# Attention slots with a projection between scores and values, and four smaller moves of work in a two-layer mixer

**Profiler page.** One profiled execution on the slowest core, in us unless ns is written; L12 is line 12 of the kernel. 1 busy time (PEld: TensorE's weight loads), 2 busy tenths in 40 slices (PEclk: granted clock), 3 DMA queues, 4 the chain that ended last, 5 costly groups with the idle time before them and its releaser, 6 DMA issues.

```text
span 1109.8 us, 19806 instructions
## 1 busy us (share of the span) xinstructions
PE 1061.7 (96%) x7652; PEld 922.0 (83%) x7660; DVE 708.3 (64%) x1530; ACT 479.3 (43%) x1080; POOL 356.3 (32%) x213
## 2 busy tenths in 40 slices
PE   8999999999979999999999999999997999999996
PEld 5786895888768898899999779588886888889996
DVE  2838997564898677355373899846589733325526
ACT  3535446343434434523363544544343444443331
POOL 1445543030123222344624453303012222233450
PEclk9999999998999999999999999999899999999998
DMA  9554222211133544214725122221113321212342
GB/s 357 218 152 135 77 76 62 77 39 39 50 107 132 169 134 152 91 63 147 237 87 152 39 76 77 62 76 40 39 39 113 124 70 46 69 58 77 124 153 81
DMA packets 36669, 114.20 MB, mean 103 GB/s; under 512 B 5592, under 2 KB 8248, under 8 KB 35680
## 3 DMA queue, kind: packets, MB, share of 16 engines
q1 hardware_dynamic: 35264, 110.43, 30.3%
q10 hardware_dynamic: 1312, 2.51, 0.6%
HBM read 105.80 MB, written 7.12 MB: 102 GB/s over the span
## 4 chain that ended last, share of the span: by engine, by line
PE 79%; DVE 11%; ACT 4%; issue 3%; POOL 1%; DMA 1%; SPq 1%; DVEq 0%; ACTq 0%
PE pj L776 18%; PE pj L778 18%; PE pj L777 18%; PE po L1104 4%; PE turned L1076 3%; PE ps L1049 3%; PE ps L1016 2%; PE pj L974 2%; DVE squares L1821 1%; PE pj L948 1%; DVE top L1681 1%; DMA bias_p<-in_wts 1%; DVE oa_s L1703 1%; DVE wide L1703 1%; PE pj L959 1%
## 5 line engine op out<-in xcount | busy, mean ns | idle before, releaser
L776 PE MATMUL pj<-h_hi,w_hi 128*128 128x272 f32 (+1 forms) x1528 | 456.3, 299 | 1.9 <-POOL w_lo L2014 1.5
L778 PE MATMUL pj<-h_lo,w_hi 128*128 128x272 f32 (+1 forms) x1528 | 448.0, 293 | 0.0
L777 PE MATMUL pj<-h_hi,w_lo 128*128 128x272 f32 (+1 forms) x1528 | 446.3, 292 | 0.0
L2014 POOL TENSOR_TENSOR w_lo<-ring,w_hi 128x1024 fp32r<-128x1024 f32 x99 | 245.2, 2477 | 509.3 <-ACT w_hi L1192 509.3
L776 PEld LDWEIGHTS pj<-h_hi,w_hi 128*128 128x128 f32 x1528 | 291.4, 191 | 12.6 <-issue 9.2
L777 PEld LDWEIGHTS pj<-h_hi,w_lo 128*128 128x128 f32 x1528 | 291.6, 191 | 0.3
L778 PEld LDWEIGHTS pj<-h_lo,w_hi 128*128 128x128 f32 x1528 | 290.5, 190 | 0.1
L1192 ACT ACTIVATE w_hi<-ring 128x1024 fp32r<-128x1024 f32 x99 | 105.0, 1061 | 75.8 <-PE pj L778 57.4
L1821 DVE CUSTOM_DVE_ANT_0 squares<-ring,silu_c 128x1024 f32<-128x1024 f32 x64 | 94.6, 1479 | 8.9 <-DMA ring<-in_wts 7.5
L1779 DVE TENSOR_SCALAR probs<-probs,inv 128x128 f32<-128x128 f32 (+4 forms) x136 | 77.8, 572 | 4.8
L2050 POOL TENSOR_TENSOR logit<-logit 128x272 f32<-128x272 f32 x32 | 30.6, 956 | 149.3 <-ACT logit L1279 149.3
(11 more groups left out here) (289 smaller groups left out, 1667.3 us busy)
## 6 DMA issues: line engine op xcount, KB each, us to landing
ring<-in_wts SPq DMA_DIRECT2D x150, 512.0 KB, 3.6
wide<-in_xT SPq DMA_DIRECT2D x4, 1088.0 KB, 7.4
wide<-in_wts SPq DMA_DIRECT2D x6, 512.0 KB, 15.1
ring<-in_wts SPq DMA_DIRECT2D x6, 384.0 KB, 3.0
x_between<-wide ACTq DMA_DIRECT2D x8, 272.0 KB, 2.3
wide<-x_between SPq DMA_DIRECT2D x2, 1088.0 KB, 5.5
bias_p<-in_wts SPq DMA_DIRECT2D x4, 512.0 KB, 13.2
bias_p<-bias_rows SPq DMA_DIRECT2D x1, 2048.0 KB, 8.3
```

The lines of the kernel that those rows point to most:

```text
L776: pe.matmul(out, hi, h_hi[:, k, cols], start=(k == first), stop=False)
L777: pe.matmul(out, lo, h_hi[:, k, cols], start=False, stop=False)
L778: return pe.matmul(out, hi, h_lo[:, k, cols], start=False, stop=(k == stop))
L2014: pool.tensor_tensor(lo, w(splits[n]), hi.bitcast(F32), ALU.subtract).then_inc(s_wlo, 1)
```

**Old kernel.**

- median of 3 runs: 1110.79 us (1109.14 to 1112.08)
- the profiled execution: 1111.59 us, its span 1109.8 us
- TensorE matmul busy: 1061.7 us (96%)
- VectorE busy: 708.3 us (64%)
- ScalarE busy: 479.3 us (43%)
- GpSimd busy: 356.3 us (32%)
- mean granted TensorE clock: 0.979
- chain that ended last: PE 79%, DVE 11%, ACT 4%, issue 3%
- the same chain, from 296 to 334 us only: issue 20.9%, DVE squares L1821 18.4%, DVE kr L1682 7.9%, DVE probs L1779 7.4%, PE po L1104 7.1%

**Task.**

```python
shift, scale, gate = jnp.split(jax.nn.silu(c) @ w_ada + b_ada, 3, axis=-1)
h = rmsnorm(x, g_norm) * (1 + scale[:, None]) + shift[:, None]
z = h @ w_in
cq, ckv, kr, ga, qb, kb, vb, qi, ki, wi, gb, ma, mb = jnp.split(z, split_idx, axis=-1)
q = (rmsnorm(cq, g_qnorm) @ w_uq).reshape(B, T, MLA_HEADS, NOPE_DIM + ROPE_DIM)
ckv = rmsnorm(ckv, g_kvnorm)
kr = rope(kr, pos)
...
# latent attention: kn, va = ckv @ w_ukv per head
s = (jnp.einsum('bqhn,bshn->bhqs', q_nope, k_nope)
     + jnp.einsum('bqhr,bsr->bhqs', q_rope, k_rope)).astype(jnp.float32) * MLA_SCALE
p = jax.nn.softmax(jnp.where(chunk_visible(qpos, kpos), s, -jnp.inf), axis=-1)
oa = jnp.einsum('bhqs,bshv->bqhv', p, v)
...
ya = (oa * jax.nn.silu(ga)) @ w_oa
yb = (ob * jax.nn.silu(gb)) @ w_ob
m = jax.nn.sigmoid(ma) * ya + jax.nn.sigmoid(mb) * yb
x = x + gate[:, None] * (m @ w_out)
```

**Change tried.** Five things differ. The order inside a slot: the first projection of the slot stands between the scores and the values of two slots ago, on TensorE and on ScalarE; a second one stays at the end. The "ada" tiles: none in the four slots ahead of the first dp slot any more, and two in every second dp slot instead of every fourth (one in the others). The sums of squares for the norms of ckv and cq stand among the projections instead of behind them. The eight copies of the rotary key into `k_mla` stand among ScalarE's copies of ckv and cq instead of ahead of those of "uk". The product of `apply_sample_values` takes two heads in one matmul of 64 columns instead of one head in 32.

```diff
@@ -156,7 +156,7 @@
 def ada_places(layer):
 
     first = attention_slots().index([("dp", 0, 0), ("dp", 4, 0)])
-    where = list(range(first - 4, first)) + [first + d for d in range(2 * NH) for _ in range(2 if d % 4 == 1 else 1)]
+    where = [first + d for d in range(2 * NH) for _ in range(1 + d % 2)]
     places = {}
     for n, j in zip(ada_tiles(layer), where):
         places.setdefault(j, []).append(n)
@@ -583,7 +583,7 @@
         per_layer = {
             s_par: 64, s_cache: 112, s_raw: 2, s_swp: 1, s_wtn: 1, s_vb: 2, s_vbf: 2, s_vtn: 2, s_gahi: 8, s_galo: 4, s_galo1: 4,
             s_gbhi: 8, s_gblo: 8, s_mhi: 16, s_mlo: 16, s_xsq: 16, s_xsum: 14, s_xst: 2, s_xrt: 2, s_iq: 4, s_kx: 2,
-            s_kxc: 1, s_kr8: 1, s_wi: 1, s_isc: 32, s_irl: 32, s_iac: 32, s_sel: 4, s_gin: 32, s_gad: 16, s_gat: 16, s_lat: 10,
+            s_kxc: 1, s_kr8: NH, s_wi: 1, s_isc: 32, s_irl: 32, s_iac: 32, s_sel: 4, s_gin: 32, s_gad: 16, s_gat: 16, s_lat: 10,
             s_lsq: 5, s_lst: 5, s_lrt: 2, s_lno: 2, s_ctc: 1, s_kv: 8, s_qn: 8, s_qrw: 4, s_qsw: 4, s_qr: 4, s_qap: 2, s_qac: 2,
             s_sco: NS, s_max: NS, s_exp: NS, s_pro: NS, s_ptt: NS, s_ptc: NS, s_pv: NS, s_oat: 1, s_oev: uses, s_qkb: 10,
             s_mth: 32, s_m: 16, s_xup: 16, s_gch: 3, s_kio: 16, s_xld[0]: 16, s_xld[1]: 16}
@@ -912,13 +912,8 @@
                     pe.wait_ge(s_irl, at(s_irl, len(isteps)))
                     pe.transpose(pt[0][0:TS, 0:P], raw_v[:, TP:NT], ident[:, :]).then_inc(s_vtn, 1)
 
-                    for kind, n in (("ckv", 2), ("cq", 3)):
-                        for t in range(n):
-                            for b in range(2):
-                                project((kind, t, b))
-
-                    pe.wait_ge(s_irl, at(s_irl, len(isteps)))
-                    for n in range(5):
+                    def sum_squares(n):
+
                         pe.wait_ge(s_lsq, at(s_lsq, n + 1))
                         for b in range(2):
                             out = ps[:, b, 0:HF] if n < 2 else pt[b][:, 0:HF]
@@ -926,9 +921,22 @@
                                              start=(n in (0, 2)), stop=(n in (1, 4)))
                         last.then_inc(s_lst, 1)
 
+                    for t in range(2):
+                        for b in range(2):
+                            project(("ckv", t, b))
+                    for t in range(3):
+                        for b in range(2):
+                            project(("cq", t, b))
+                            if t == 1 and b == 0:
+                                pe.wait_ge(s_irl, at(s_irl, len(isteps)))
+                            if t and not b:
+                                sum_squares(t - 1)
+                    sum_squares(2)
                     for t in range(EARLY_GB):
                         for b in range(2):
                             project(("gb", t, b))
+                            if t == 0:
+                                sum_squares(3 + b)
 
 
                     pe.wait_ge(s_lno, at(s_lno, 1))
@@ -1044,7 +1052,7 @@
                         elif kind == "mp":
                             if h == 0 and i == 0:
                                 pe.wait_ge(s_qr, at(s_qr, 4))
-                                pe.wait_ge(s_kr8, at(s_kr8, 1))
+                                pe.wait_ge(s_kr8, at(s_kr8, NH))
                                 pe.wait_ge(s_kv, at(s_kv, 8))
                             pe.matmul(out[:, 0:n], q_mla[0:96, h, P * i:P * i + P], k_mla[0:96, h, 0:n],
                                       start=True, stop=False)
@@ -1129,10 +1137,10 @@
                         pe.wait_ge(s_oev, at(s_oev, ends[last_ms] + 1))
                         loaded("uvs", 0)
                         wt = w((layer, "uvs", 0))[:, 0:1024].rearrange("p (c n) -> p c n", c=2)
-                        for hh in range(NH):
+                        for t in range(NH // 2):
                             for c in range(2):
-                                last = pe.matmul(po[:, TS * hh:TS * hh + TS], wt[:, c, P * (hh // 2):P * (hh // 2) + P],
-                                                 oa_s[:, c, TS * hh:TS * hh + TS], start=(c == 0), stop=(c == 1))
+                                last = pe.matmul(po[:, 2 * TS * t:2 * TS * t + 2 * TS], wt[:, c, P * t:P * t + P],
+                                                 oa_s[:, c, 2 * TS * t:2 * TS * t + 2 * TS], start=(c == 0), stop=(c == 1))
                         last.then_inc(s_oat, 1)
 
                     def output(job):
@@ -1155,11 +1163,13 @@
                     for j in range(len(slots) + 2):
                         if j < len(slots):
                             scores(slots[j])
+                        for job in fill_at.get(j, ())[0:1]:
+                            project(job)
                         if j >= 2:
                             values(slots[j - 2])
                         if 1 <= j <= len(slots):
                             turn(slots[j - 1])
-                        for job in fill_at.get(j, ()):
+                        for job in fill_at.get(j, ())[1:]:
                             project(job)
                         if j >= 2 and slots[j - 2][0] == last_ms:
                             apply_sample_values()
@@ -1343,6 +1353,8 @@
                         if n >= 3:
                             act.wait_ge(s_lst, at(s_lst, n - 2))
                         act.activation(squares[:, n % 3, :], dst, ACT.Square).then_inc(s_lsq, 1)
+                        for h in range(2 * n, min(2 * n + 2, NH)):
+                            act.activation(k_mla[64:96, h, :], kr[64:96, 0:TP], ACT.Copy).then_inc(s_kr8, 1)
                     act.wait_ge(s_lst, at(s_lst, 2))
                     act.activation(rstd[0].rearrange("p (b t) -> p b t", b=2), ps[:, :, 0:HF], ACT.Sqrt,
                                    bias=eps[:, :], scale=1.0 / KVL).then_inc(s_lrt, 1)
@@ -1355,10 +1367,6 @@
                         for b in range(2):
                             gate(("gb", t, b))
                         prepare()
-
-                    for h in range(NH):
-                        last = act.activation(k_mla[64:96, h, :], kr[64:96, 0:TP], ACT.Copy)
-                    last.then_inc(s_kr8, 1)
 
                     act.wait_ge(s_kio, at(s_kio, 16))
                     for t in range(4):
@@ -1475,10 +1483,12 @@
                         if j < len(slots):
                             for s in slots[j]:
                                 exp(s)
+                        for job in fill_at.get(j, ())[0:1]:
+                            filler(job)
                         if j:
                             for s in slots[j - 1]:
                                 turn_out(s)
-                        for job in fill_at.get(j, ()):
+                        for job in fill_at.get(j, ())[1:]:
                             filler(job)
 
                     output_hi(gate_b, 4, range(3), 0, s_gbhi)
```

**Effect.** Run time went up by 0.68%.

The changed kernel takes 1120.24 us (median of 6 runs, 1116.56 to 1123.58) against 1112.05 us (1109.14 to 1116.41) for the kernel before: ratio 1.0068, 95% interval 1.0039 to 1.0098. It is slower, by about 8 us, where 16 us less was forecast.

The account below looks back on a forecast made before the run. TensorE was taken to set the time nearly everywhere, the change paying where it does not. 21.5 us removed less 6 given back made 15.5 us less, 1095 us, with a range of 1087 to 1104 us.

Parts of the forecast that it names:

- what the new order gives back: Slots without a projection and layer ends: scores and values directly behind transposes need their copies; some 5 us lost.
- the new order removes no wait: Order inside an attention slot: the prediction saw no wait that the new order removes, so it counted no gain.
- The "ada" tiles: Last mp slots: four tiles gone, about 11.8 us less VectorE work, TensorE bounds; 6.5 us per layer, 13.0 us gained.
- The sample product: Sample product: half the matmuls, whose time at 32 columns hardly depends on width; about 3.5 of 7.3 us gained.
- The tiles in the sparse slots: dp slots: moved tiles raise VectorE from 25.92 to about 28.9 of 32 us, under TensorE's time; perhaps 1 us lost.
- The copies of the rotary key and the sums of squares: Ahead of "uk" TensorE waited 4.8 us, at the sums of squares 1.2 us; 5 us of these 6 counted as gained.
- The way to the slower side: Values wait 0.43 us for a copy in some 72 slots: 31 us lost against 21.5 gained, about 1120 us; slower 0.04.

**Why the prediction was wrong.**

**The main cause.** The new order inside a slot costs more than the four other moves gain. With the old order put back and the other moves kept, the kernel took 1079.34 us (ratio to before 0.9696, 0.9655 to 0.9737); with the new order added to that, 1120.24 us: 40.9 us lost, against a gain of 33.3. Most of the cost comes from a buffer. There are three tiles of probabilities, so the exponential of a slot's second head must wait for the transposes of the slot before, and the change puts these behind a projection of some 3 us. ScalarE's idle time ahead of exponentials that transposes ended was 111.4 us in the changed kernel and 13.1 us with the old order; TensorE's latent scores waited 19 times for such an exponential in the changed kernel, 9.9 us in all, and not once with the old order put back. With a fourth tile of probabilities and nothing else different, the changed kernel took 1096.13 us: 24.1 of the 40.9 us came back. The same tile with the old order gave nothing (1081.70 us, ratio 0.9709). The order alone, added to the kernel before, cost 34.0 us (1146.67 us); why it costs some 7 us more beside the other moves is not shown.

**The step that failed: what the new order gives back.** The prediction priced it at some 5 us, for values and scores that follow the transposes at once and need their copies; it cost 40.9 us. The wait that it priced exists (6.7 us of values waiting for copies in the changed kernel, 6.1 + 0.6), but it was the smaller matter. The prediction looked at what the moved instructions read and not at which buffers they set free: the exponentials' wait for a tile of probabilities is in none of its terms. It followed TensorE's queue alone, and two others had work behind the moved instructions: ScalarE's exponentials behind the transposes, and VectorE's normalisation behind the product with the gates, which waits for the values. That second wait was 57.4 us on VectorE with four tiles and the new order against 14.2 with the old order and three tiles; with the product moved behind the normalisation, the kernel with four tiles and the new order took 1091.45 us (0.9802 of before, instead of 0.9850), about 5 us better. Attention was timed in two phases of each layer: the latent one, from its first score to the first sparse score, and the sparse one, from there to its last values. By these lengths 41.3 us between the orders split into 25.9 for the tile (of which about 3 go with the granted clock, 0.99 instead of 1.00 in the sparse phases of the changed kernel: an estimate, 0.01 of 155.4 and of 152.3 us), 6.7 for the gate product, and 8.7 that no run takes apart; 5.0 of these show as TensorE's waits for copies of transposes and for sample values.

**That the new order removes no wait** was also forecast, and rightly: with the old order and the four other moves TensorE was idle only 0.2 us of 98.7 in the latent phase and 0.6 of 146.2 in the sparse one. There was nothing for the new order to win.

**The "ada" tiles, forecast 13.0 us: right mechanism, too small.** The forecast was that TensorE's idle time in the last latent slots goes when four tiles leave VectorE there. With the old order and the moves TensorE's idle time in the attention phases fell by 12.8 us, from 14.5 to 1.7, which is the forecast. But the phases shortened by 27.1 us (516.5 to 489.4). The sample product is 3.5 of the rest. About 9.5 us go with the granted clock, 0.98 instead of 0.95 in the latent phase and 1.00 instead of 0.99 in the sparse one (an estimate: 0.03 of 107.6 us and 0.01 of 150.6 us, in two layers). The forecast had no term for it. So the four moves gained 33.3 us where the prediction's terms for them make 20.5, and without the order the measured time would have lain below its range, not in it: this second error hid a part of the first.

**The tiles in the sparse slots, forecast 1 us lost.** Right: over the first sparse slots VectorE was busy 29.02 of 32 us, where 28.9 was forecast, and with the old order the sparse phase did not lengthen but shortened, from 150.6 to 146.2 us. The changed kernel's longer sparse phases (155.4 and 152.3 us) are not the tiles' doing either: with the tiles back at their old slots they took 154.3 and 151.2 us, and the kernel 1128.42 us.

**The copies of the rotary key and the sums of squares, forecast 5 us.** The size is about right, in part by luck. The stage that begins with the latent keys ("uk"), for which the copies were moved, took 35.8 and 37.4 us in the two layers and now takes 33.2 in each, 6.8 us less; TensorE's wait ahead of "uk" fell from 4.8 to 1.7 us, and about 1.9 us go with the granted clock, which had been 0.95 there in the second layer and is now 1.00 (an estimate: 0.05 of 37.4 us). The short stage behind it took 5.0 instead of 3.7 us in the first layer, at a granted clock of 0.73 instead of 1.00. The 1.2 us of waiting at the sums of squares are gone from the list, but their stage did not get shorter: 94.5 and 93.8 us before, 94.0 and 94.3 with the moves and the old order. **The sample product, forecast 3.5 us:** 7.3 us busy became 3.8 with the old order (4.0 in the changed kernel).

**The way to the slower side.** The prediction named about 1120 us, and that is the time measured, but by luck: its mechanism was a wait of the values for copies in each of some 72 slots, and they waited 6 times, 6.1 us in all.

**What to carry to other kernels.**

Before an instruction is moved later in a queue, list what it lets go of, not only what it needs: with n buffers in rotation, the writer n places on waits for it, and a projection of 3 us put ahead of the reader goes straight into that wait. Look through every engine's queue for what stands behind the moved work, since the waits stood on ScalarE (111.4 us) and VectorE, and TensorE's own list showed for them mainly 19 pauses of half a microsecond. The Trainium skill, "Perfetto Trace Analysis", section Optimization Strategy, says that consistent bubbles can mean too few buffers for the next tile; this trace agrees: 9.9 us in 19 like pauses, and one more buffer gave back 24.1 us. And changes that are bundled should be timed apart: four of these five gained 33.3 us, and the fifth lost 40.9 on top of them (34.0 by itself).

**What the runs showed of the hardware.**

- The time lost with repeated pauses was larger than TensorE's listed idle time. Between the two orders the attention phases differ by 41.3 us, and TensorE's idle time in them by 26.4 (28.1 against 1.7). The other 14.9 us are counted as busy. About 3 of them go with the granted clock (0.99 instead of 1.00 in the sparse phases). Another part is how the rows list matmuls: one of a projection is listed with 0.29 us while the next one starts some 0.125 us after it, so a pause behind it shows up to 0.165 us too short; some 40 listed pauses make at most 6.6 us (an estimate). The rest, about 5 us, is not explained.
- VectorE's normalisation of 128x256 took 2.42 us, from 298.85 to 301.27, beside GpSimd's subtraction from 298.76 to 301.13, and 0.35 us right after it. An "ada" product, which reads two tiles, took 3.26 us instead of 1.22 when it began 0.37 us after such a subtraction. The Trainium skill, "SBUF — State Buffer", section Who interferes with whom, says of VectorE's two-port modes, which `tensor_scalar` (the normalisation) can enter, that whichever of VectorE and GpSimd issues first gets the shared pair of ports for the whole instruction and the other fully blocks; the first row agrees. Of a VectorE instruction with two SBUF inputs it says that it contends with a GpSimd instruction that reads SBUF; the second row agrees. Of the 64 "ada" products 13 were caught so in the changed kernel (2.98 to 3.38 us each) and 8 with the old order (3.26 to 3.40); the others took 1.21 to 1.23, and the means were 1638 and 1480 ns.
- The granted clock fell where TensorE had not been idle. In the kernel before it was 1.00 from 220 to 260 us and then 0.57 from 260 to 268, with TensorE busy throughout; from 262 to 266 us it was 0.50, the lower of its two levels. The mean over the latent phase was 0.95, 0.93 and 0.94 in the three kernels with the "ada" tiles ahead of the sparse slots, and 0.97 or 0.98 in the five with the tiles moved. Why the tiles should matter there is not shown. What such a stretch costs can be read from a short stage ahead of attention with the same matmuls in each kernel: 33 of them took 3.70 us at a granted clock of 1.00 and 5.00 us at 0.72.

```profile
208.70:212.40 3.70, 3.69 (x33) 3.65 (x33) 2.38 (x6) 0.37 (x1) 0.00 (x0) 1.00 0.63 165
...
206.80:211.80 5.00, 5.00 (x33) 4.94 (x33) 2.34 (x6) 0.37 (x1) 0.00 (x0) 0.72 0.62 213
```

The first line is the kernel before, the second the changed kernel (start and end, length, busy us of TensorE's matmuls and weight loads, VectorE, ScalarE and GpSimd with their instructions, granted clock, DMA share, GB/s).
